# Gate rows spread by a TensorE product, and mLSTM scores issued head by head

### Which function is being tuned?

```python
D_MODEL, SEQ, M_HEADS, M_DV, M_DK = 1024, 512, 8, 128, 64

def mlstm_chunkwise(q, k, v, i_pre, f_pre):
    q = q * (DK ** -0.5)
    logf = jax.nn.log_sigmoid(f_pre)
    ...
    def step(carry, inp):
        C, n, m = carry
        qb, kb, vb, ib, lfb = inp
        b = jnp.cumsum(lfb, axis=-1)
        dlog = b[..., :, None] - b[..., None, :] + ib[..., None, :]
        dlog = jnp.where(mask, dlog, -jnp.inf)
        inter = b + m[..., None]
        m_t = jnp.maximum(inter, jnp.max(dlog, axis=-1))
        w_ts = jnp.exp(dlog - m_t[..., None])
        s_qk = jnp.einsum('bhtd,bhsd->bhts', qb, kb) * w_ts
        a_inter = jnp.exp(inter - m_t)
        num = jnp.einsum('bhts,bhsv->bhtv', s_qk, vb) + a_inter[..., None] * jnp.einsum('bhtd,bhdv->bhtv', qb, C)
        den = jnp.sum(s_qk, axis=-1) + a_inter * jnp.einsum('bhtd,bhd->bht', qb, n)
        h = num / jnp.maximum(jnp.abs(den), jnp.exp(-m_t))[..., None]
        ...

def token_mixer(h, w_in, ...):
    proj = h @ w_in
    c_gate, b_gate, x_in, q, k, v, o, i_pre, f_pre, ga, gm = jnp.split(proj, SPLIT_IDX, axis=-1)
    ya = b_gate * causal_dwconv(c_gate * x_in, conv_a_w)
    qk = jax.nn.silu(causal_dwconv(jnp.concatenate([q, k], axis=-1), conv_qk_w))
    ...
    hm = mlstm_chunkwise(to_heads(q, M_DK), to_heads(k, M_DK), to_heads(v, M_DV), ig, fg)
    ...
    ym = jax.nn.sigmoid(o) * hm.astype(h.dtype)
    mix = jax.nn.sigmoid(ga) * (ya @ w_branch_a) + jax.nn.sigmoid(gm) * (ym @ w_branch_m)
    return mix @ w_out
```

### What was edited?

The gate rows no longer go through DRAM. A constant `sel` (8 x 8 x 128, ones where head and row agree) is loaded, and a product of its slice for one head (8 x 128) with the 8 x 512 rows gives that head's row on all 128 partitions in a PSUM bank (`tps[:, 0, :]`), from which ScalarE copies it to `grows`. That bank held scores before, so the scores now use the four banks of `proj` alone, one for each key block; `lstm_scores(h)` does one head, and the blocks of a head follow each other. The loop on TensorE is now: gate row of head h + 1, scores of head h, values of head h - 1, half an output block.

```diff
-SCORE_GROUPS = ((0, 0), (2, 3), (1, 1), (3, 2))
...
+        sel = part(work, 6656, MH * P).rearrange("p (h m) -> p h m", h=MH)
...
-        gate_dram = nc.dram_tensor("gate_rows", (MH, T), F32).ap()
-
...
-        def score_at(h, s):
-
-            bank = ((proj[:, 0, :], proj[:, 1, :], proj[:, 2, :], proj[:, 1, :]),
-                    (proj[:, 3, :], tps[:, 0, :], proj[:, 2, :], tps[:, 0, :]))[h % 2][s]
-            first = (0, 0, 256 * (h % 2), T - P)[s]
-            return bank[:, first:first + T - s * P]
...
-            def lstm_scores(i):
-                for n, group in enumerate(SCORE_GROUPS):
-                    if i:
-                        pe.wait_ge(p_ready, 2 * TB * (i - 1) + TB + (TB if n else 1))
-                    for e, s in enumerate(group):
-                        if (e, s) == (1, 2):
-                            pe.wait_ge(rs_done, H * TB + 2 * TB * i + 4)
-                        q = slice(QK * e, QK * e + QK)
-                        m = pe.matmul(score_at(e, s), kT2[q, i, s * P:(s + 1) * P], qT2[q, i, s * P:T],
-                                      start=True, stop=True)
-                        m.then_inc(rs_done, 1)
+            def gate_rows(h):
+                if h:
+                    pe.wait_ge(gate_held, h)
+                pe.matmul(tps[:, 0, :], sel[0:MH, h, :], mrow[0:MH, 3, :], start=True, stop=True).then_inc(nm_done, 1)
+
+            def lstm_scores(h):
+                q = slice(QK * (h % 2), QK * (h % 2) + QK)
+                for s in range(TB):
+                    if h:
+                        pe.wait_ge(p_ready, TB * (h - 1) + s + 1)
+                    pe.matmul(proj[:, s, s * P:T], kT2[q, h // 2, s * P:(s + 1) * P], qT2[q, h // 2, s * P:T],
+                              start=True, stop=True).then_inc(rs_done, 1)
...
                 token_pair(V_FIRST + m, S_V2 + k, u, 4 * (N_IN1 - 1) + 4 * k, hT, of_tokens)
-            pe.wait_ge(cols_ready, 2)
+                if u:
+                    if k == 0:
+                        pe.wait_ge(cols_ready, 2)
+                    gate_rows(k)
...
-            lstm_scores(0)
-            output_half(0)
-            for i in range(1, MH // 2 + 1):
-                lstm_values(2 * i - 2)
-                output_half(2 * i - 1)
-                if i < MH // 2:
-                    lstm_scores(i)
-                lstm_values(2 * i - 1)
-                if i < MH // 2:
-                    output_half(2 * i)
+            for h in range(MH + 1):
+                if h < MH:
+                    if 0 < h < MH - 1:
+                        gate_rows(h + 1)
+                    lstm_scores(h)
+                if h:
+                    lstm_values(h - 1)
+                    output_half(h - 1)
...
-            act.dma_start(gate_dram, mrow[0:MH, 3, :]).then_inc(rows_stored, 16)
...
-            def gate_rows_asked(h):
-
-                act.dma_start(grows[:, h % 2, :], gate_dram[h:h + 1, :].to_broadcast([P, T])).then_inc(in_rows[h % 2], 16)
-
-            act.wait_ge(rows_stored, 16)
-            for h in range(2):
-                gate_rows_asked(h)
+            def gate_rows_held(h):
+
+                act.wait_ge(nm_done, h + 1)
+                act.activation(grows[:, h % 2, :], tps[:, 0, :], ACT.Copy).then_inc(gate_held, 1)
...
+                if m % 2:
+                    gate_rows_held(m // 2)
...
                 if s == TB - 1 and h + 2 < MH:
-                    gate_rows_asked(h + 2)
+                    gate_rows_held(h + 2)
...
-                v.wait_ge(in_rows[h % 2], 16 * (h // 2 + 1))
+                v.wait_ge(gate_held, h + 1)
...
-                v.wait_ge(rs_done, H * TB + 2 * TB * (h // 2) + (2 * TB if s else 2))
+                v.wait_ge(rs_done, H * TB + n + 1)
                 v.wait_ge(w_exp, n + 1)
-                link(v.scalar_tensor_tensor(mP[:, h % 2, at:at + T - s * P], score_at(h, s), QK ** -0.5,
+                link(v.scalar_tensor_tensor(mP[:, h % 2, at:at + T - s * P], proj[:, s, s * P:T], QK ** -0.5,
                                             wts[:, n % 2, s * P:T], ALU.mult, ALU.mult))
```

More of the change, by code:

```diff
@@ L393, in build @@
         v_ones, if_done, if_act, ln_done = sem("v_ones"), sem("if_done"), sem("if_act"), sem("ln_done")
-        rows_ready, cols_done, cols_ready = sem("rows_ready"), sem("cols_done"), sem("cols_ready")
+        rows_ready, cols_done, cols_ready, nm_done = sem("rows_ready"), sem("cols_done"), sem("cols_ready"), sem("nm_done")
         w_arg, w_exp, p_ready, num_done, num_free = (sem("w_arg"), sem("w_exp"), sem("p_ready"), sem("num_done"),
@@ L398, in build @@
         ym_part, g_sig, mixT_ready = sem("ym_part"), sem("g_sig"), sem("mixT_ready")
-        o_sig, rows_stored = sem("o_sig"), sem("rows_stored")
-        in_rows = [sem(f"in_rows{k}") for k in range(2)]
+        o_sig, gate_held = sem("o_sig"), sem("gate_held")
         pick_arg, pick_step, picks_done = sem("pick_arg"), sem("pick_step"), sem("picks_done")
@@ L1107, in _ @@
                 tile_pair(n, job, hT, of_tokens)
-            pe.wait_ge(in_lstm, 16 * 3)
+            pe.wait_ge(in_lstm, 16 * 4)
             for c in range(DC):
@@ L1564, in _ @@
             act.dma_start(convw, d["conv_w"]).then_inc(in_conv, 16)
-            for t, n in ((tri[:, :], "tri"), (bif, "b_if"), (wif, "w_if")):
+            for t, n in ((tri[:, :], "tri"), (bif, "b_if"), (wif, "w_if"), (sel[0:MH, :, :], "sel")):
                 act.dma_start(t, d[n]).then_inc(in_lstm, 16)
@@ L2353, in _ @@
                 v.tensor_tensor(yaT[:, 2 * m + 2:2 * m + 4, :], ctmp, bsb, ALU.mult).then_inc(mixed_in, 1)
-            v.wait_ge(in_lstm, 16 * 3)
+            v.wait_ge(in_lstm, 16 * 4)
             v.wait_ge(if_done, 1)
@@ L2578, in constants @@
     away = np.arange(2 * T - P, dtype=np.float32)[None, :] - (T - P) - np.arange(P, dtype=np.float32)[:, None]
+    sel = np.zeros((MH, MH, P), np.float32)
+    sel[np.arange(MH), np.arange(MH)] = 1.0
     return {
@@ L2584, in constants @@
         "iota": np.ascontiguousarray(np.broadcast_to(np.arange(NK, dtype=np.float32), (P, NK))),
+        "sel": sel,
     }
```

### What did one profiled run look like?

How to read it: one execution, slowest core, us unless ns; L and a number is a source line. 1 busy time by engine, 2 the same in 40 slices (tenths; PEclk the granted TensorE clock), 3 DMA queues, 4 the chain that set the end, 5 groups by cost and what they waited for, 6 DMA issues and landing times. The chain is left out here.

```text
span 3273.5 us, 49328 instructions
## 1 busy us (share of the span) xinstructions
PE 3149.4 (96%) x17264; PEld 2143.2 (65%) x17264; DVE 2439.8 (75%) x5274; ACT 1213.2 (37%) x3315; POOL 757.9 (23%) x688
## 2 busy tenths in 40 slices
PE   8999999999999999998999999999999999999996
PEld 5854558656666666666877688456755666666564
DVE  3554699998887886777575744389999887887777
ACT  1251105896554550002012201110798554554001
POOL 0000143433223332320000000034433322332222
PEclk9999999999999999998999999999999999999998
DMA  4173237999999999992222222232999999999997
GB/s 181 78 275 124 78 116 272 383 421 394 422 422 406 422 422 421 421 420 104 90 78 84 78 80 88 109 116 103 345 398 401 412 422 422 408 422 421 421 422 305
DMA packets 132604, 933.50 MB, mean 285 GB/s; under 512 B 15298, under 2 KB 16194, under 8 KB 20834
## 3 DMA queue, kind: packets, MB, share of 16 engines
q0 software_dynamic: 73728, 536.90, 40.1%
q1 hardware_dynamic: 53856, 381.71, 29.2%
q10 hardware_dynamic: 4866, 13.02, 1.1%
HBM read 929.43 MB, written 2.14 MB: 285 GB/s over the span
## 5 line engine op out<-in xcount | busy, mean ns | idle before, releaser
L1003 PE MATMUL proj<-wring,hT 128*128 128x512 f32 x2048 | 944.5, 604 | 27.5 <-DVE hT L2129 27.1
L553 POOL DMA_INDIRECT ring<-in_experts,idx x512 | 603.8, 1179 | 1271.1 <-DVE xn L2080 1181.0
L2064 DVE SCALAR_TENSOR_TENSOR ring<-ring,xn 128x1024 f32<-128x1024 f32 x512 | 619.8, 1222 | 238.0 <-DMA ring<-in_experts,idx 237.9
L994 PE MATMUL obk<-hT,wring 128*128 128x256 f32 x3072 | 694.4, 380 | 0.0
L994 PEld LDWEIGHTS obk<-hT,wring 128*128 128x128 f32 x3072 | 584.7, 190 | 158.3 <-issue 87.6
L1003 PEld LDWEIGHTS proj<-wring,hT 128*128 128x128 f32 x2048 | 372.5, 191 | 415.0 <-issue 369.2
L2080 DVE SCALAR_TENSOR_TENSOR xn<-ring,coef,xn 128x1024 f32<-128x1024 f32 x512 | 635.6, 1282 | 8.8
L1430 ACT ACTIVATE hot<-iotab,away 128x128 bf16<-128x128 bf16 x1792 | 548.8, 392 | 0.1
L1417 ACT ACTIVATE gelu<-dots 128x2 f32<-128x2 f32 (+1 forms) x246 | 49.9, 203 | 919.8 <-DVE ring L2064 919.8
L599 POOL TENSOR_TENSOR ring<-ring 128x2048 bf16<-128x2048 bf16 x14 | 56.9, 4062 | 1182.2 <-DVE ring L2020 1182.2
L956 PEld LDWEIGHTS tps<-hT,hot 128*128 128x128 bf16 x6144 | 188.0, 96 | 95.7 <-issue 51.3
(11 more groups left out here) (357 smaller groups left out, 3074.0 us busy)
## 6 DMA issues: line engine op xcount, KB each, us to landing
wring<-in_slabs SPq DMA_DIRECT2D x355, 1024.0 KB, 8.9
ring<-in_experts,idx POOLq DMA_INDIRECT x512, 13.6
x_res<-in_x SPq DMA_DIRECT2D x8, 512.0 KB, 11.5
ring<-in_keys ACTq DMA_DIRECT2D x2, 1024.0 KB, 7.5
xn<-gate_rows ACTq DMA_DIRECT2D x8, 256.0 KB, 3.1
out<-x_res SPq DMA_DIRECT2D x4, 512.0 KB, 2.6
ring<-ada_rows ACTq DMA_DIRECT2D x1, 1536.0 KB, 6.4
hT<-in_xT SPq DMA_DIRECT2D x1, 1024.0 KB, 10.2
```

The costliest lines, as they stand in the source:

```text
L553: pool.indirect_dma_start(rows[:, r, :], None, d[f"experts{layer + 1}"], bass.IndirectOffsetOnAxis(idx[:, k, r:r + 1], 0)).then_inc(row[r] ...
L994: m = pe.matmul(obk[:, j % 2, 0:DT], wring[:, k, at + c * P:at + (c + 1) * P], hT[:, c, GB * P:T], start=(c == 0), stop=(c == DC - 1))
L1003: m = pe.matmul(proj[:, 2 * b + c, :], coefs[:, b * P:(b + 1) * P], wring[:, k, at + c * 512:at + (c + 1) * 512], start=False, stop=False, ...
L2064: v.scalar_tensor_tensor(rows[:, r, 0:D], rows[:, r, 0:D], 1.0, xn[:, r % GB, :], ALU.mult, ALU.mult, accum_out=dots[:, r:r + 1]).then_inc ...
```

### How fast was the old version?

| | before |
|---|---|
| median of 3 runs | 3271.98 us (3268.89 to 3275.37) |
| the profiled execution: time, span | 3275.37 us, 3273.5 us |
| TensorE matmul busy | 3149.4 us (96%) |
| VectorE busy | 2439.8 us (75%) |
| ScalarE busy | 1213.2 us (37%) |
| GpSimd busy | 757.9 us (23%) |
| mean granted TensorE clock | 0.988 |
| DMA | 933.50 MB, mean 285 GB/s |

### What was expected?

The prediction took TensorE to bound the mLSTM stage; +15.8 us for scores and gate products, +0.7 of wait and -1.0 of idle time gave +15.5 us, 3272.0 to 3287.5 us, range 3281 to 3293.

### What happened to the run time?

The kernel now needs 0.67% more time.

The changed kernel takes 3296.97 us (median of 3 runs, 3296.54 to 3298.39) against 3271.98 us before: ratio 1.0067, 95% interval 1.0054 to 1.0082, that is 18 to 27 us slower. The forecast was 3287.5 us with a range of 3281 to 3293: the direction holds, the size does not. The profiled execution after took 3289.19 us, before 3275.37 us; single executions of one kernel lie several microseconds apart, so the cause is read from the stage and not from the difference of two spans. Over all of its 17 executions the changed kernel took 3289.19 to 3298.39 us, with a median of 3293.53, so the three that give the 25 us lie on the slow side. Two executions of over 14000 us, one of the kernel before and one of the kernel with a gate product added, are left out of the ratios and intervals.

What follows compares the result with a forecast made beforehand.

Steps and rivals of the forecast that it cites:

- That the stage passes its loss on nearly whole: mLSTM heads of the second block: TensorE, busy 58.85 of 60 us, sets the span, so its loss enters the time nearly whole.
- The scores, forecast +8.6 us: Scores on TensorE, no longer issued in pairs: eight heads take 18.0 us instead of 9.4 us for four pairs, +8.6 us.
- The gate products, forecast +7.2 us: Each head's gate row spread over the partitions by a 512-column product on TensorE: 8 x 0.9 = +7.2 us.
- The wait behind the first scores, forecast +0.7 us: Output half behind the first scores gone, so the values of head 0 wait for VectorE: about +0.7 us.
- the 1.0 forecast: Small idle time of TensorE in the mLSTM stage, about 1 us, may go in turn: -1.0 us.

### Why the loss came, and why it was larger than forecast

**The main cause.** The change gives TensorE, which already set the pace of the mLSTM stage, 24 us more to do or to wait for: 9.4 us because the scores of two heads no longer run side by side, 8.4 us for eight gate products, and 7.4 us of waiting and half clock behind the first scores and in the next heads; 1.2 us of idle time that TensorE had before was given back. In the trace the stage takes 24.0 us longer, and the difference of the medians is 25.0 us (3271.98 to 3296.97; interval 18 to 27).

**That the stage passes its loss on nearly whole: borne out.** TensorE was busy 58.85 of 60 us there, and the 3.5 us in which it later waits for VectorE are 3.5 us in both traces. From the end of the stage to the end of the program it is 1455.0 us before and 1452.8 after, so at most some 2 us were taken up. With the gate rows left on DMA the stage was 11.8 us longer and the time 11.6 us (8 to 16). In two other kernels the time rose by less than the stage: with the blocks of each pair issued head after head 2.3 us (-1 to 6) for 5.9, and with the gap behind the first scores filled 13.2 us (9 to 19) for 18.0.

**The scores, forecast +8.6 us: right mechanism, slightly small.** A pair of heads took 2.36 us before; one head alone takes 2.35 us after. Two products of 64 rows each on different halves of the array thus cost as much as one. The 1.76 ns for a column taken from the output products is a little low for these blocks, which take 1.84 ns, so the term is +9.4 us. That the order of issue does it, and not the count or the size of the products, is shown by the kernel before with the blocks of each pair issued head after head: 3.97 us for a pair and a stage 5.9 us longer. The Trainium skill, "TensorE: Matmul & The Clock Gate", section "The mechanism", says that products at different row positions of the array overlap; the 2.36 us agree with it.

**The gate products, forecast +7.2 us: right mechanism, small by 1.2 us.** Each took 1.05 us instead of 0.9. With eight such products added to the kernel before, read by nobody, the stage grew by 8.2 us and the time by 4 to 10 us. So TensorE had no slack for them, although no wait of TensorE for the transfers that they replace shows before.

**The wait behind the first scores, forecast +0.7 us: the term was too small.** The forecast put it at the values of head 0. In the trace it comes earlier: with the half output block gone from between, the scores of head 1 wait for the banks that VectorE frees block by block. With the gate rows on DMA this was 1.34 us at full clock (3.69 instead of 2.35 us), and with the gate product on 128 rows 2.0 us at full clock (4.36 instead of 2.35 us). About 2.0 of the 7.4 us are therefore waiting; this is an estimate, from the kernel nearest to the changed one.

**The clock: the step that was missing.** The forecast took every product at full clock. In the changed kernel the granted clock fell from 1.00 to 0.50, from 2.4 to 1.2 GHz, three times in the stage, in each of two profiled executions and at the same heads. The values products of heads 0, 1 and 3, the same work as in other heads at 2.34 us, took 4.28, 3.69 and 3.98 us, together 4.9 us more; with 2.5 us in the scores of heads 1 and 2, wait included, that is the 7.4 us, of which about 5.4 us go to the clock. What TensorE did before the first fall: 8-row and 64-row products from 1754.47 us on, with waits for VectorE between the blocks, and none on 128 rows. Before the two later falls it did a gate product and the scores of one head, without a wait. Two edits tested this. With the gate product on all 128 rows, by zeros, the second and third fall were gone and the kernel took 3288.08 us instead of 3293.92. With half an output block put back behind the first scores, the gate product on 8 rows again, there was no fall at all: the stage had a granted clock of 1.00, took 75.2 us in all, and the kernel took 9 to 19 us more than before. So neither the short product nor the head-by-head scores brought the clock down by themselves: both are still there at full clock. In these traces the first fall needed the disturbed start, and the later ones that start and the short products together. The Trainium skill, "TensorE: Matmul & The Clock Gate", section "What's actually happening", says that the gate between 1.2 and 2.4 GHz goes by how busy the array has been. The two levels agree with the trace; here the clock fell although TensorE was counted busy for 4.08 of the 4.57 us in which it first did, and in the later falls for all of the time ahead of them.

**The sum.** Forecast 15.5 us; found 24.0. The missing 8.5 us are 5.4 of clock, 1.3 of wait (2.0 instead of 0.7), 1.2 of the gate products and 0.8 of the scores, less 0.2 of idle time that came back beyond the 1.0 forecast. The upper end of the range, 21 us above before, held no loss of clock.

**What stays open.** First, what starts the fall, the wait or the missing 128-row work between the first two heads: a gate product of 128 rows and 0.96 us between their scores did not prevent it. Second, why only some heads are hit. A gate product on 8 rows and scores on 64 rows also ran ahead of the values of heads 2, 4 and 5 of the changed kernel, and these took 2.34 us. Third, the first fall came at different moments, 5.2 and 5.4 us after the first scores in the changed kernel, 6.8 with the gate rows on DMA and 7.9 with the gate product on 128 rows, and no run shows how much the falls depend on such a shift; each of these kernels but the changed one has one profiled execution. Last, with the gap filled the time rose by less than the stage. The part behind the stage alone took 1449.7 to 1455.0 us in the eight traces, so a few microseconds of a single trace's span are not the stage's.

### What carries over to other kernels?

Where heads of 64 rows share a partition tile, issue their products in turn, block by block. Two heads took 2.36 us in turn, 3.97 us directly one after the other, and 4.70 us with other work between. Before a transfer is replaced by a product, ask which of the two engines has slack: on the busiest one even a product with 8 rows is paid in full by its columns. When filler work between two steps of a pipeline is taken away, ask which engine the next step then waits for. And after reordering TensorE's work, compare the length of an equal product across the stage and the granted clock: here the clock was halved in places while the busy share stayed near 100%.

### What did the runs show of the hardware that was not expected?

- The granted clock fell to 0.50 in a stretch with TensorE counted busy for 78.64 of 79.13 us; it stayed at 1.00 in the same stage when the gap behind the first scores was filled.
- A product of 8 rows and 512 columns in float32 took 1.05 us between score blocks, the same with 128 rows 0.96 us: fewer rows made it no faster.
- Blocks of two heads on different row halves keep part of their overlap even when issued in series: 3.97 us for a pair, against 2.36 us in turn and 4.70 us for two heads apart.
